# A recurrent layer with its decay squared by a second exponential, one scan for two sequences, and a new order around the last weight splits

**Trace summary.** One profiled execution on the slowest core, in us unless ns is written; L12 is line 12 of the kernel. 1 busy time (PEld: TensorE's weight loads), 2 busy tenths in 40 slices (PEclk: granted clock), 3 DMA queues, 4 the chain that ended last, 5 costly groups with the idle time before them and its releaser, 6 DMA issues.

```text
span 1229.1 us, 23116 instructions
## 1 busy us (share of the span) xinstructions
PE 1192.3 (97%) x8968; PEld 1175.4 (96%) x8968; DVE 770.7 (63%) x1121; ACT 570.7 (46%) x812; POOL 159.9 (13%) x192
## 2 busy tenths in 40 slices
PE   7999999999998999999999999999997999999996
PEld 6999999899998999999999999999996999999996
DVE  6756655734438655655786666456888766665566
ACT  5544443544435444443564444344674544443353
POOL 4000011100004000002230000121235400000122
PEclk9999999999999999999999999999998999999998
DMA  7544444534334554445455444445452554444542
GB/s 284 187 165 154 147 157 165 171 104 142 104 107 138 171 171 167 147 143 170 153 184 181 161 167 150 164 148 193 145 177 85 184 171 161 154 153 143 183 146 93
DMA packets 35802, 193.19 MB, mean 157 GB/s; under 512 B 3840, under 2 KB 6160, under 8 KB 22560
## 3 DMA queue, kind: packets, MB, share of 16 engines
q1 hardware_dynamic: 34800, 187.86, 45.2%
q0 software_dynamic: 944, 4.51, 1.0%
HBM read 188.78 MB, written 3.58 MB: 157 GB/s over the span
## 4 chain that ended last, share of the span: by engine, by line
PE 89%; DVE 6%; issue 2%; DMA 1%; ACT 1%; POOL 1%; SPq 0%; DVEq 0%; POOLq 0%
PE bank L1044 21%; PE bank L1046 20%; PE bank L1045 20%; PE z L1045 8%; PE z L1046 8%; PE z L1044 8%; PE z L1101 2%; DVE w_lo L712 2%; PE z L1080 1%; PE bank L1119 1%; DVE xg_lo L721 1%; DVE u_ext L851 1%; DMA x_res<-in_x 1%; POOL gated L416 1%; DMA raw<-in_up 0%
## 5 line engine op out<-in xcount | busy, mean ns | idle before, releaser
L466 ACT ACTIVATE w_hi<-raw 128x1024 fp32r<-128x1024 f32 (+2 forms) x410 | 370.9, 927 | 353.6 <-PE bank L1046 277.8
L712 DVE TENSOR_TENSOR w_lo<-raw,w_hi 128x1024 fp32r<-128x1024 f32 (+2 forms) x410 | 452.9, 1122 | 87.4 <-ACT w_hi L466 84.4
L1044 PE MATMUL bank<-xg_hi,w_hi 128*128 128x288 f32 x1536 | 460.5, 300 | 10.8 <-DVE w_lo L743 8.2
L1045 PE MATMUL bank<-xg_lo,w_hi 128*128 128x288 f32 x1536 | 455.1, 296 | 0.0
L1046 PE MATMUL bank<-xg_hi,w_lo 128*128 128x288 f32 x1536 | 453.8, 295 | 0.0
L1044 PEld LDWEIGHTS bank<-xg_hi,w_hi 128*128 128x128 f32 x1536 | 289.9, 189 | 12.9 <-issue 9.5
L1046 PEld LDWEIGHTS bank<-xg_hi,w_lo 128*128 128x128 f32 x1536 | 291.0, 189 | 0.0
L1045 PEld LDWEIGHTS bank<-xg_lo,w_hi 128*128 128x128 f32 x1536 | 290.5, 189 | 0.4
L1045 PE MATMUL z<-h_lo,w_hi 128*128 128x288 f32 x704 | 207.7, 295 | 0.0
L1046 PE MATMUL z<-h_hi,w_lo 128*128 128x288 f32 x704 | 207.5, 295 | 0.0
L1044 PE MATMUL z<-h_hi,w_hi 128*128 128x288 f32 x704 | 206.5, 293 | 0.0
(11 more groups left out here) (185 smaller groups left out, 1224.2 us busy)
## 6 DMA issues: line engine op xcount, KB each, us to landing
raw<-in_up SPq DMA_DIRECT2D x87, 1024.0 KB, 4.8
raw<-in_down SPq DMA_DIRECT2D x64, 704.0 KB, 4.0
raw<-in_qkv SPq DMA_DIRECT2D x24, 512.0 KB, 4.5
raw<-in_ple SPq DMA_DIRECT2D x16, 640.0 KB, 3.9
raw<-in_lru_in SPq DMA_DIRECT2D x6, 1024.0 KB, 4.9
raw<-in_lru_o SPq DMA_DIRECT2D x8, 640.0 KB, 3.9
raw<-in_wo SPq DMA_DIRECT2D x4, 1024.0 KB, 4.8
raw<-in_lru_g SPq DMA_DIRECT2D x4, 1024.0 KB, 5.0
```

Source lines behind the costliest of these rows:

```text
L466: nc.scalar.activation(w_hi[slot][:, cols], raw[slot][:, cols], ACT.Copy).then_inc(w_hi_done, 1)
L712: nc.vector.tensor_tensor(w_lo[slot][:, cols], raw[slot][:, cols], w_hi[slot][:, cols].bitcast(F32), ALU.subtract).then_inc(w_lo_done, 1)
L1044: nc.tensor.matmul(out, w_hi[slot][:, cols], hi[:, k, 0:width], start=start, stop=False)
L1045: nc.tensor.matmul(out, w_hi[slot][:, cols], lo[:, k, 0:width], start=False, stop=False)
```

**Starting point.**

| what | before |
| --- | --- |
| median of 3 runs | 1230.87 us (1229.18 to 1233.34) |
| profiled execution: its time, its span | 1231.06 us, 1229.1 us |
| busy share of the span: PE, DVE, ACT, POOL | 97%, 63%, 46%, 13% |
| PE busy, 900 to 920 us (lru_g) | 20.00 of 20 us, granted clock 1.00 |
| PE busy, 920 to 930 us | 6.03 of 10 us, granted clock 0.96 |
| PE busy, 930 to 940 us | 6.23 of 10 us, granted clock 0.70 |
| PE busy, 940 to 945 us | 3.53 of 5 us, granted clock 0.78 |
| PE busy, 945 to 950 us | 5.00 of 5 us, granted clock 0.88 |

**Reference program.**

```python
def lru_mixer(xn, h0, conv0, w_in, conv_w, conv_b, w_a, b_a, w_x, b_x, lam, w_o):
    gx = xn @ w_in
    gate = jax.nn.gelu(gx[..., :D_RNN])
    u = gx[..., D_RNN:]
    ...
    c = conv_b + sum(ext[:, j:j + T] * conv_w[j] for j in range(CONV_W))
    ...
    log_a = (-LRU_C * jax.nn.softplus(-lam.astype(jnp.float32))) * r.astype(jnp.float32)
    a = jnp.exp(log_a)
    bterm = jnp.sqrt(-jnp.expm1(2.0 * log_a)) * (gin * c).astype(jnp.float32)
    bterm = bterm.at[:, 0].add(a[:, 0] * h0.astype(jnp.float32))
    _, h = lax.associative_scan(_lin_combine, (a, bterm), axis=1)
    y = (h.astype(xn.dtype) * gate) @ w_o
    return y, h[:, -1], new_conv
```

**Modification.** ScalarE computes the squared decay as a second exponential of the same argument with scale -2 (GpSimd multiplied the decay by itself), both halves at the end of gates, and the decays themselves move into lru_g. The two halves' roots go ahead of the split of the last lru_g group on ScalarE. The two scans of a chunk become one over 292 columns: GpSimd sets the decay in the column ahead of the sample to zero, and the stored state is copied into the addend there, so the scan restarts by itself. VectorE's squared root arguments, addend and scans are interleaved with the weight splits. GpSimd does all five late addends before its first gated product, and each gated product is two instructions (256 and 32 columns). In lru_o groups 0 and 2 TensorE alternates between the two output tiles for each chunk.

```diff
@@ GpSimd
             for half in range(2):
                 pool.wait_ge(a_done, half + 1)
-                if half == 1:
-                    pool.wait_ge(gated_used, 2)
-                for m in range(HALF):
-                    nc.gpsimd.tensor_tensor((a_square, gated)[half][:, m, :], rate[:, half * HALF + m, :],
-                                            rate[:, half * HALF + m, :], ALU.mult).then_inc(a_square_done, 1)
+                nc.gpsimd.memset(rate[:, half * HALF:(half + 1) * HALF, SAMPLE - 1:SAMPLE], 0.0).then_inc(rate_cut, 1)
...
-            for m in range(HALF, KR - 2):
+            for m in range(HALF, KR):
                 late_addend(m)
+            pool.wait_ge(late_addend_done, HALF)
+            nc.gpsimd.tensor_copy(conv[:, HALF:KR, SAMPLE - 1:SAMPLE], vec["h0"][:, HALF:KR].unsqueeze(2)) \
+                .then_inc(late_state_set, 1)
             for m in range(KR):
-                if m == HALF:
-                    for late in range(KR - 2, KR):
-                        late_addend(late)
...
-                nc.gpsimd.tensor_tensor(y_now[m % HALF][:], u_ext[:, m, 0:TOK], gate_g[:, m, :], ALU.mult) \
-                    .then_inc(y_prod, 1)
+                nc.gpsimd.tensor_tensor(y_now[m % HALF][:, 0:SEQ], u_ext[:, m, 0:SEQ], gate_g[:, m, 0:SEQ], ALU.mult)
+                nc.gpsimd.tensor_tensor(y_now[m % HALF][:, SEQ:TOK], u_ext[:, m, SAMPLE:SAMPLE + DEC],
+                                        gate_g[:, m, SEQ:TOK], ALU.mult).then_inc(y_prod, 1)
@@ ScalarE
                         if n == 3:
-                            decayed(0)
+                            squared_decay(0)
+                            squared_decay(1)
                     elif kind == "lru_g":
+                        if n == 1:
+                            b_root(0)
+                            b_root(1)
                         part(nxt, 0)
                         part(nxt, 1)
                         if n == 0:
+                            decayed(0)
                             decayed(1)
-                        if n == 1:
-                            b_root(0)
-                            b_root(1)
...
+                def squared_decay(half):
                     ms = slice(half * HALF, (half + 1) * HALF)
                     act.wait_ge(tanh_done, half + 1)
+                    if half == 1:
+                        act.wait_ge(gated_used, 2)
+                    nc.scalar.activation((a_square, gated)[half][:], rate[:, ms, :], ACT.Exp, scale=-2.0) \
+                        .then_inc(a_square_done, 1)
@@ VectorE
             def scan(m):
+                dve.wait_ge(rate_cut, m // HALF + 1)
                 if m < HALF:
-                    dve.wait_ge(addend_done, 1)
+                    dve.wait_ge(state_set, 1)
                 else:
-                    dve.wait_ge(late_addend_done, m - HALF + 1)
-                nc.vector.tensor_tensor_scan(u_ext[:, m, 0:SEQ], rate[:, m, 0:SEQ], conv[:, m, 0:SEQ], 0.0,
-                                             ALU.mult, ALU.add)
-                nc.vector.tensor_tensor_scan(u_ext[:, m, SEQ:TOK], rate[:, m, SAMPLE:SAMPLE + DEC],
-                                             conv[:, m, SAMPLE:SAMPLE + DEC], vec["h0"][:, m:m + 1],
-                                             ALU.mult, ALU.add).then_inc(h_done, 1)
+                    dve.wait_ge(late_state_set, 1)
+                nc.vector.tensor_tensor_scan(u_ext[:, m, 0:CW], rate[:, m, :], conv[:, m, :], 0.0, ALU.mult, ALU.add) \
+                    .then_inc(h_done, 1)
...
                     .then_inc(addend_done, 1)
+                dve.wait_ge(addend_done, 1)
+                nc.vector.tensor_copy(conv[:, ms, SAMPLE - 1:SAMPLE], vec["h0"][:, ms].unsqueeze(2)) \
+                    .then_inc(state_set, 1)
...
+                            if n == 0:
+                                b_square(0)
+                            elif n == 1:
+                                addend()
+                                scan(0)
                             part(nxt, 0)
-                            if n == 2:
+                            if n == 0:
+                                b_square(1)
+                            elif n == 1:
+                                scan(1)
+                                scan(2)
+                            elif n == 2:
                                 y_low(0)
                                 y_low(1)
                             part(nxt, 1)
-                            if n == 0:
-                                b_square(0)
-                            elif n == 1:
-                                b_square(1)
-                                addend()
-                                for m in range(HALF):
-                                    scan(m)
+                            if n == 1:
+                                scan(3)
+                                scan(4)
                             elif n == 2:
@@ TensorE
+                    if kind == "lru_o" and n in (0, 2):
+                        for j, k in enumerate(outs[0][2]):
+                            pe.wait_ge(y_done, k + 1)
+                            for o, (out, operand, ks, opens, closes) in enumerate(outs):
+                                if j == 0 and o == 1:
+                                    pe.wait_ge(w_lo_done, parts + 2)
+                                last = product(out, slot, o * HALF + j, operand, k, TOK, opens and j == 0,
+                                               closes and j == HALF - 1)
+                        last.then_inc(tiles_done, 1)
+                        return
```

More of the change, by code:

```diff
@@ L261, in build @@
         addend_done, late_addend_done = sem("addend_done"), sem("late_addend_done")
+        rate_cut, state_set, late_state_set = sem("rate_cut"), sem("state_set"), sem("late_state_set")
         h_done, gelu_done = sem("h_done"), sem("gelu_done")
@@ L660, in tanh_s @@
                     nc.scalar.activation(u_ext[:, ms, 0:CW], rate[:, ms, :], ACT.Tanh).then_inc(tanh_done, 1)
+                def squared_decay(half):
+                    ms = slice(half * HALF, (half + 1) * HALF)
+                    act.wait_ge(tanh_done, half + 1)
+                    if half == 1:
+                        act.wait_ge(gated_used, 2)
+                    nc.scalar.activation((a_square, gated)[half][:], rate[:, ms, :], ACT.Exp, scale=-2.0) \
+                        .then_inc(a_square_done, 1)
                 def decayed(half):
                     ms = slice(half * HALF, (half + 1) * HALF)
-                    act.wait_ge(tanh_done, half + 1)
+                    act.wait_ge(a_square_done, half + 1)
                     nc.scalar.activation(rate[:, ms, :], rate[:, ms, :], ACT.Exp, scale=-1.0).then_inc(a_done, 1)
@@ L845, in scan @@
             def scan(m):
+                dve.wait_ge(rate_cut, m // HALF + 1)
                 if m < HALF:
-                    dve.wait_ge(addend_done, 1)
+                    dve.wait_ge(state_set, 1)
                 else:
-                    dve.wait_ge(late_addend_done, m - HALF + 1)
-                nc.vector.tensor_tensor_scan(u_ext[:, m, 0:SEQ], rate[:, m, 0:SEQ], conv[:, m, 0:SEQ], 0.0,
-                                             ALU.mult, ALU.add)
-                nc.vector.tensor_tensor_scan(u_ext[:, m, SEQ:TOK], rate[:, m, SAMPLE:SAMPLE + DEC],
-                                             conv[:, m, SAMPLE:SAMPLE + DEC], vec["h0"][:, m:m + 1],
-                                             ALU.mult, ALU.add).then_inc(h_done, 1)
+                    dve.wait_ge(late_state_set, 1)
+                nc.vector.tensor_tensor_scan(u_ext[:, m, 0:CW], rate[:, m, :], conv[:, m, :], 0.0, ALU.mult, ALU.add) \
+                    .then_inc(h_done, 1)
             def b_square(half):
                 ms = slice(half * HALF, (half + 1) * HALF)
-                dve.wait_ge(a_square_done, (half + 1) * HALF)
+                dve.wait_ge(a_square_done, half + 1)
                 nc.vector.scalar_tensor_tensor(out=u_ext[:, ms, 0:CW], in0=(a_square, gated)[half][:], scalar=1.0,
@@ L974, in step @@
                                     scan(m)
-                            else:
+                            elif n == 3:
                                 dve.wait_ge(h_done, KR)
@@ L979, in step @@
                                 nc.vector.tensor_copy(tails[:, :, 2 * HALO + 1:2 * HALO + 2],
-                                                      u_ext[:, :, TOK - 1:TOK]) \
+                                                      u_ext[:, :, SAMPLE + DEC - 1:SAMPLE + DEC]) \
                                     .then_inc(tails_done, 2)
@@ L1271, in step @@
                                 pe.wait_ge(c_done, k + 1)
-                            if kind == "lru_o" and n in (0, 2) and o == 0:
-                                pe.wait_ge(y_done, k + 1)
                             if kind == "ple" and n == 0 and turn is None and tile == phase.tiles - 2:
```

**After the run.** About level: a run takes 0.25% less time than it did.

The changed kernel takes 1227.76 us, the median of 14 runs (1225.58 to 1229.46), against 1230.97 us of before (14 runs). The ratio is 0.9975, with a 95% interval from 0.9967 to 0.9982: about 3.1 us faster, where 7 were forecast.

A forecast was written before the change was run, and what follows sets the result against it. TensorE waits on VectorE through the recurrence chain, some 12 us; an earlier addend and 6 us from scans, less added work, start second-half products about 7 us sooner, with everything behind moving along: 1224 us, range 1220.5 to 1227.5.

The forecast's parts named there:

- the right chain: TensorE's waits and lower clock, some 12 us, hang on one chain through the recurrence, beginning with GpSimd's ten squares.
- a change of less than 0.3%: Whole kernel: time within 0.3% of before, chance 0.12; faster by over 0.3% had 0.84, slower 0.04.
- the size of the scans: VectorE's scans: 0.78 and 0.61 us a chunk become one of perhaps 0.7 us, saving 3 us for each five.
- The squares and the addend: Squares by exponential cost ScalarE 1.4 us a half; the first addend on VectorE comes only 4 to 5 us sooner.
- What stood against it: Costs against the savings: two weight splits between first scans, state copies, a late addend before second-half scans, GpSimd's cut product.
- GpSimd's cut product: GpSimd's gated product in two instructions costs about 0.2 us more for each of ten.
- The 6.2 us gap: TensorE's wait for the first low part of the gated output should nearly close, since alternating halves take chunks as they appear.
- The second output group's gap: TensorE's wait for that group's weight split, still behind the last scans, remains at 3 to 4 us.
- its way to a slower kernel: Roots ahead of the last gate weights' split and slower GpSimd products delay both splits; new lower-clock gaps give about 1235 us.
- The clock and the part behind: Granted clock 0.70 from 930 to 940 us loses roughly 2 us more; everything behind the second half's products moves along.
- these 1.7 us: TensorE's wait where the next layer starts, counted in the some 12 us hanging on the recurrence chain.

**Why the prediction was wrong.**

The prediction had the right sign and the right chain, and was too large by a factor of two: 7 us expected, 3.1 us measured (1227.76 against 1230.97 us), outside its range. It had given a change of less than 0.3%, which this is, a chance of 0.12.

**The main cause of the outcome.** What the kernel gained comes mostly from GpSimd's 11.7 us of squares leaving the chain: on the kernel before, the squares by exponential alone gave 2.1 of the 3.1 us (1228.82 us, ratio 0.9983, interval 0.9972 to 0.9993). The mark for the rest is VectorE's weight split for the third group of lru_o, the output product, since it stands behind all of VectorE's scans: by the traces it came 3.6 us sooner after the change and 2.1 us sooner with the exponential alone. With two scans a chunk and the gated product in one instruction put back, it came 1.2 us later than in the changed kernel (0.8 us later than with that product alone put back). The new place of roots and splits gave nothing measurable (1228.39 us with the old one, the same ratio 0.9975). What the alternating halves and the order of GpSimd's late addends give by themselves was not measured. What kept the gain small is that VectorE's instructions take longer while GpSimd works beside them. With GpSimd's late addends and products cut to 8 columns, which leaves most of that work out, VectorE's same instructions from its first reading of a product in lru_g (the stage ahead of lru_o) to that split took 28.3 us in place of 34.7, and the kernel 1221.78 us. These 6 us are not the scans alone: splits, copies and low parts shortened too, and in that trace the recurrent layer has no stretch at the lower clock.

**The step that failed: the size of the scans.** The prediction took 1.4 us for the two scans of a chunk (128 channels) and "perhaps 0.7 us" for the one over 292 columns, and so a saving of 6 us for ten chunks. Measured by the distance to the next instruction, ten pairs took 12.3 us before, and ten single scans 9.7 us after: 2.7 us saved, not 6. The 1.4 us is a sum of two mean durations, which overlap in the profile; by the distance a pair took 1.23 us. The larger part of the error is the single scan: 0.97 us in the mean where 0.7 was taken. The 0.7 us was right for a scan alone: 0.68 us in GpSimd's pause at 930.87 us, 0.67 us with GpSimd at 8 columns. Beside GpSimd it was 0.9 to 1.3 us. The trace of the kernel before already had this, in the timelines of VectorE and GpSimd:

```profile
934.43 0.68 DVE L851 TENSOR_TENSOR_SCAN u_ext<-rate,conv 128x256 f32<-128x256 f32 x1
935.03 0.26 DVE L853 TENSOR_TENSOR_SCAN u_ext<-rate,vecs_sb,conv 128x32 f32<-128x32 f32 x1
...
935.56 0.68 DVE L851 TENSOR_TENSOR_SCAN u_ext<-rate,conv 128x256 f32<-128x256 f32 x1
936.16 0.65 DVE L853 TENSOR_TENSOR_SCAN u_ext<-rate,vecs_sb,conv 128x32 f32<-128x32 f32 x1
...
935.42 1.31 POOL L435 TENSOR_TENSOR hidden<-u_ext,gate_g 128x288 f32<-128x288 f32 x1 [2.70 <-DVE u_ext L853]
```

The scan over 32 columns took 0.26 us while GpSimd waited and 0.65 us while it ran a product. The mean of 0.61 us, from which the prediction worked, was thus mostly time lost beside the other engine, and the merged scan lost time there too: 0.3 us each in the mean.

The Trainium skill has a rule for it, in "SBUF — State Buffer", section "Who interferes with whom": "A DVE instruction with two SBUF inputs contends with a GpSimd instruction that reads SBUF". A scan has two such inputs, decay and addend, and the traces agree: 0.67 us with GpSimd nearly idle, up to 1.3 us beside it.

**The squares and the addend: right.** The addend, the product on VectorE that the first scans wait for, was expected 4 to 5 us sooner; it came 4.8 us sooner.

**What stood against it: near in total, but made of other parts.** The prediction's 4 to 5 us for the addend and 6 us for the scans, with 7 us as their net, leave 3 to 4 us for what stood against them. Of that it gave 2 us to GpSimd's cut product (below), and it listed the two weight splits that now lie between the first scans and the copy of the state without a price. They took 2.7 and 0.8 us. That the total fits is luck. So from the addend to the third lru_o group's split VectorE needed 26.0 us, 1.3 us more than the 24.8 before: 3.5 us for splits and copy, less 2.7 us saved by the scans, and 0.4 us for all other instructions of the stretch, which took slightly longer. Of the addend's 4.8 us, 3.6 were left.

**GpSimd's cut product.** It was priced at 0.2 us a chunk, a figure that no row shows. In the trace the first five products take 1.6 us each in place of 0.9, but with the product in one piece the kernel took 1227.29 us, the same ratio 0.9975, and VectorE's stretch up to the same split was 0.4 us longer. The cut does not explain the shortfall.

**The gaps.** The 6.2 us gap before the first output product was to nearly close: 0.85 and 0.97 us are left of it. The second output group's gap was to stay, at 3 to 4 us: it is 3.5 us. The size is partly luck: with the next layer's first load cut, a program that is the same up to there, the split came at the same time and the gap was 1.9 us, since there the clock had fallen sooner and TensorE came later to the wait. Not in the sum was a new gap of 1.3 us in lru_g, since the roots stand ahead of that split; the prediction had named this as its way to a slower kernel. With ScalarE's roots and VectorE's splits in their old places this gap was gone, but the ratio was the same; in its trace TensorE waited 2.4 us for the first low part in place of 0.8.

**The clock and the part behind.** The prediction put about 2 us of products at the lower clock among what hangs on the chain, from the stretch of 930 to 940 us alone, and said that all behind moves along. In the profiled execution the clock gave almost nothing back: TensorE worked for 3.7 and 3.4 us at the lower of the two levels (1.2 of 2.4 GHz, granted 0.50) before, and twice for 3.4 us after; half of that is lost, by estimate 3.6 us before and 3.4 after. One of the stretches had moved to the next layer's start, where TensorE waited 2.3 us for a weight load and its split (1.7 us before). The prediction had counted these 1.7 us among what hangs on the recurrence; they hang, at least in part, on that load, for which ScalarE waited 3.9 us before and 4.5 after. With it cut from 1024 to 640 KB this gap was 1.1 us, its clock stayed full, and the kernel took 1226.32 us, a ratio of 0.9960 (0.9947 to 0.9973), against 0.9975 (0.9967 to 0.9982) for the change. How much of the lower clock the median of the changed kernel pays is open: of it there is one trace, and of five variants that waited 1.0 to 2.2 us at the same place four kept a granted clock of 1.00 behind the gap, while the fifth, with the old place of roots and splits and a gap of 2.1 us, fell to 0.50 in the longest of its executions. The mean granted clock of whole executions, other layers included, was 0.991 in the median of the changed kernel's 14 runs and 0.990 in that of 42 runs of the kernel before, so the medians show no loss.

**What to carry to other kernels.**

The mean duration of an instruction holds what its neighbours do to it: before a saving is priced from a mean, compare the instances while the other engine works with those while it pauses. Work taken off one engine's list helps only by the time that the busiest engine behind it becomes free; here VectorE had no idle time between the addend and the splits that TensorE waits for, so bringing its first operand forward and putting other work in between cancelled out. In such a stretch the work of the engine that slows it is the next thing to reduce, as the 6 us of the nearly idle GpSimd show; that kernel left the work out, so one that does it elsewhere cannot be expected to gain all of them.

**What the runs showed that had not been expected.**

A gap's length alone does not decide whether TensorE's clock falls behind it. In the kernel with the product in one piece, a gap of 1.9 us at 927.4 us was followed by a granted clock of 0.50, and gaps of 2.2 us at 935.5 and 967.0 us by 1.00. In the kernel with GpSimd on 8 columns, gaps of 2.0 and 2.2 us left it at 1.00.

Even a copy of five columns was slowed: VectorE's copy of the state took 0.68 us while GpSimd ran its addends, and 0.22 us with GpSimd on 8 columns. And cutting GpSimd's product in two, which lengthens GpSimd's own work, left VectorE's four scans beside it shorter: 3.59 us with the cut, 4.25 us with the product in one piece.
